# A decoder step with 16 pairs of experts: an earlier third weight load, an interleaved tail, and a table of tokens built in four column strips

## What was changed

- Sync issues the loads of pair 2 directly after the last store of normed rows to `hd`; the waits for the table, the plan and the first gather are gone. For this the routing data leaves the third slot for the space behind the normed rows, and the logits have a buffer of their own.
- The table: the marks of the 32 blocks (`pair_hot`) are now the stationary operand and the marks of the rows (`row_hot`) stream. Choice g goes to column strip g % 4, so that four partial tables lie one under the other in 128 partitions. VectorE copies them to SBUF, and one more product with four stacked unit matrices adds the strips and turns the table.
- The tail: every tile of `yd` has a buffer of its own and is fetched without waiting for an earlier one; `WG` is loaded in two halves of columns, the second after two of the fetches. TensorE no longer waits for the last output block before it turns the embeddings, and ScalarE waits for the last-but-one store only where there are spare blocks. The rows are turned without their norm; the norm's factor is the scale of the sigmoid. The projections of the embeddings, the turns and the gate's products are interleaved, and the last norm of a tile stands right after its two halves.

The diff without the moves of the logits and the semaphores' names:

```diff
...
@@ -1359,22 +1358,22 @@
     slots = [arena.at(0, [P, SLOT]), arena.at(SLOT, [P, SLOT]), arena.at(C_AT, [P, SLOT])]
     weights = [w.rearrange("p (e x) -> p e x", e=2) for w in slots]
     behind0, behind1, behind2 = arena.room(0, SLOT), arena.room(SLOT, 2 * SLOT), arena.room(C_AT, C_AT + SLOT)
-    yg = [behind0([P, 2, D]) for _ in range(2)]
-    sq = behind0([P, NTILE, D])
+    yg = [behind0([P, 2, D]) for _ in range(NTILE)]
+    sq = behind0([P, 2, D])
     wproj = behind1([P, 2, D])
     pin = behind1([P, NTILE, PLE])
     gf = behind1([P, D])
     pT = behind1([P, 2, T])
     PP = behind1([P, NTILE, D])
     WG = behind2([P, KD, D])
-    xn = [behind2([P, D]) for _ in range(2)]
     sgp = [behind2([P, 512]) for _ in range(2)]
     hTn = arena.at(HT2_AT, [P, KD, T])
     cst, wr, gffn, gple, bias = kept
     c_ = lambda name: cst[:, CONST2[name][0]:CONST2[name][0] + CONST2[name][1]]
     ident = c_("ident")
-    routing = arena.room(C_AT, C_AT + SLOT)
+    routing = arena.room(HT2_AT, C_AT)
     row_hot = routing([P, 10, P])
+    stacked, strips = routing([P, NPAIR]), routing([P, P])
     rt = routing([P, 2860])
     keep = shared["keep"]
     at = [0]
...
@@ -1437,11 +1436,14 @@
     def load_down(sp, w, pair, done):
         sp.dma_start(weights[w][:, :, 4096:6144], weights_of("expert_down", pair).rearrange("e (p k) m -> p e (k m)", k=2)).then_inc(done, 16)
 
+    def load_gate_half(sp, q):
+        sp.dma_start(WG[:, :, 512 * q:512 * q + 512], a["w_ple_gate"][0].rearrange("(p k) m -> p k m", k=KD)[:, :, 512 * q:512 * q + 512]).then_inc(S["gate_weights_loaded"], 16)
+
     def projected(g):
 
         n, q = g // 2, g % 2
         if n < NTILE - 1:
-            return bank[2 + g % 4][0:ROWS[n], :]
+            return bank[2 + g % 2][0:ROWS[n], :]
         return bank[2][NSM * q:NSM * q + NSM, :]
 
     def tile_rows(x, n):
@@ -1455,9 +1457,6 @@
             sp.wait_ge(x_normed, NTILE + n + 1)
             for i in range(2):
                 sp.dma_start(hd[i * T + n * P:i * T + n * P + ROWS[n], :], HN[0:ROWS[n], n, :]).then_inc(S["x_stored"], 16)
-        sp.wait_ge(S["table_ready"], 1)
-        sp.wait_ge(S["plan_ready"], 1)
-        sp.wait_ge(rows_gathered[0], 16)
         load_gate_up(sp, 2, 2, gate_up_loaded[2])
         load_down(sp, 2, 2, down_loaded[2])
 
@@ -1476,7 +1475,7 @@
         sp.dma_start(wproj, a["w_ple_proj"][0].rearrange("(k p) m -> p k m", p=P)).then_inc(S["embeddings_loaded"], 16)
         sp.dma_start(gf, a["norm_final"].partition_broadcast(P)).then_inc(S["final_gain_loaded"], 16)
         sp.wait_ge(S["block_ready"], E_PAIRS - 1)
-        sp.dma_start(WG, a["w_ple_gate"][0].rearrange("(p k) m -> p k m", k=KD)).then_inc(S["gate_weights_loaded"], 16)
+        load_gate_half(sp, 0)
 
         extra = sp.value_load(inb[0:1, :], min_val=0, max_val=NOV)
         sp.wait_ge(S["block_ready"], E_PAIRS)
@@ -1492,9 +1491,9 @@
             sp.wait_ge(rows_stored[k], 16 * (E_PAIRS // 2))
         sp.wait_ge(S["extra_y_free"], extra + E_PAIRS)
         for n in range(NTILE):
-            if n >= 2:
-                sp.wait_ge(S["row_added"], 2 * n - 2)
-            sp.dma_start(yg[n % 2][0:ROWS[n]], yd.rearrange("(i t) d -> t i d", i=2)[n * P:n * P + ROWS[n]]).then_inc(rows_fetched[n % 2], 16)
+            sp.dma_start(yg[n][0:ROWS[n]], yd.rearrange("(i t) d -> t i d", i=2)[n * P:n * P + ROWS[n]]).then_inc(rows_fetched[n], 16)
+            if n == 1:
+                load_gate_half(sp, 1)
         for n in range(NTILE):
             sp.wait_ge(S["y_ready"], n + 1)
             dst = o["y_prompt"][0, n * P:(n + 1) * P, :] if n < 4 else o["y_sample"].rearrange("b t d -> (b t) d")
@@ -1585,8 +1584,8 @@
 
         act.wait_ge(S["plan_ready"], 1)
         extra = act.value_load(inb[0:1, :], min_val=0, max_val=NOV)
-        act.wait_ge(rows_stored[0], 16 * (E_PAIRS // 2))
         with act.If(extra > 0):
+            act.wait_ge(rows_stored[0], 16 * (E_PAIRS // 2))
             with act.Fori(0, extra) as i:
                 act.wait_ge(S["gate_up_ready"], i + (E_PAIRS + 1))
                 A_(sg[0], bank[2][:, 0:DE], ACT.Sigmoid).then_inc(S["sigmoid_ready"], 1)
@@ -1597,36 +1596,42 @@
                 A_(yb[0][:, 0:512], bank[4], ACT.Copy)
                 A_(yb[0][:, 512:1024], bank[5], ACT.Copy).then_inc(S["block_taken"], 1)
 
-        for n in range(NTILE):
-            take_embedding(n)
-        for g in range(2 * NTILE):
-            take_projection(g)
-        for n in range(NTILE):
+        def square_row(n):
+            r = ROWS[n]
             act.wait_ge(S["row_added"], 2 * n + 2)
-            A_(sq[0:ROWS[n], n, :], X1[0:ROWS[n], n, :], ACT.Square, accum_out=ssq[0:ROWS[n], n:n + 1]).then_inc(squares_summed, 1)
+            A_(sq[0:r, n % 2, :], X1[0:r, n, :], ACT.Square, accum_out=ssq[0:r, n:n + 1]).then_inc(squares_summed, 1)
             act.wait_ge(mean_square_ready, 2 * NTILE + n + 1)
-            A_(ssq[0:ROWS[n], n:n + 1], ssq[0:ROWS[n], n:n + 1], ACT.Sqrt).then_inc(root_ready, 1)
+            A_(ssq[0:r, n:n + 1], ssq[0:r, n:n + 1], ACT.Sqrt).then_inc(root_ready, 1)
 
         def gate_sigmoid(g):
             n, r = g // 2, ROWS[g // 2]
+            act.wait_ge(S["rate_ready"], n + 1)
             act.wait_ge(S["gate_ready"], g + 1)
             if g >= 2:
                 act.wait_ge(S["emb_added"], g - 1)
-            A_(sgp[g % 2][0:r], two_halves(bank, g), ACT.Sigmoid).then_inc(S["gate_sigmoid_ready"], 1)
+            A_(sgp[g % 2][0:r], two_halves(bank, g), ACT.Sigmoid, scale=ssq[0:r, n:n + 1]).then_inc(S["gate_sigmoid_ready"], 1)
 
         def last_norm(n):
             r = ROWS[n]
             act.wait_ge(S["emb_added"], 2 * n + 2)
-            A_(sq[0:r, n, :], X1[0:r, n, :], ACT.Square, accum_out=ssq[0:r, n:n + 1]).then_inc(squares_summed, 1)
+            A_(sq[0:r, n % 2, :], X1[0:r, n, :], ACT.Square, accum_out=ssq[0:r, n:n + 1]).then_inc(squares_summed, 1)
             act.wait_ge(mean_square_ready, 3 * NTILE + n + 1)
             A_(ssq[0:r, n:n + 1], ssq[0:r, n:n + 1], ACT.Sqrt).then_inc(root_ready, 1)
 
+        for n in range(NTILE):
+            take_embedding(n)
+        for g in range(4):
+            take_projection(g)
+        square_row(0)
+        take_projection(4)
+        for n in range(1, NTILE):
+            square_row(n)
         for n in range(NTILE):
             gate_sigmoid(2 * n)
             gate_sigmoid(2 * n + 1)
-            if n:
-                last_norm(n - 1)
-        last_norm(NTILE - 1)
+            for g in ((5,), (6, 7), (8, 9), (), ())[n]:
+                take_projection(g)
+            last_norm(n)
 
     def vector(dve):
         v = nc.vector
@@ -1684,6 +1689,7 @@
             link(last)
             link(v.tensor_reduce(dst, EP, AX.X, ALU.add))
 
+        link(v.tensor_reduce(stacked, ident.rearrange("p (s b) -> p b s", s=4), AX.X, ALU.add))
         by_choice(base, bc(c_("slot0").unsqueeze(1), P, 5, 32))
         v.tensor_scalar(odd, base, float(ODD), float(CAP), ALU.is_ge, ALU.mult)
 
@@ -1725,8 +1731,10 @@
         link(v.tensor_scalar(eo, eo, float(E_PAIRS - 1), None, ALU.min))
         v.tensor_copy(ieo, eo)
         v.tensor_copy(inb, incl[:, 15:16]).then_inc(S["plan_ready"], 1)
+        dve.wait_ge(S["strips_summed"], 1)
+        v.tensor_copy(strips, bank[3][:, 0:P]).then_inc(S["strips_taken"], 1)
         dve.wait_ge(S["table_summed"], 1)
-        v.tensor_scalar(idxT[:, :], bank[3][:, 0:NPAIR], float(UNUSED), None, ALU.add).then_inc(S["table_ready"], 1)
+        v.tensor_scalar(idxT[:, :], bank[2][:, 0:NPAIR], float(UNUSED), None, ALU.add).then_inc(S["table_ready"], 1)
         def take_x(b):
             dve.wait_ge(S["rows_turned"], b + 1)
             for h in range(2):
@@ -1758,31 +1766,25 @@
                 dve.wait_ge(S["silu_ready"], i + (E_PAIRS + 1))
                 v.tensor_tensor(hid[0], sg[0], bank[2][:, DE:2 * DE], ALU.mult).then_inc(S["hidden_ready"], 1)
 
-        for n in range(NTILE):
+        def combine(n):
             r = ROWS[n]
-            dve.wait_ge(rows_fetched[n % 2], 16 * (n // 2 + 1))
+            dve.wait_ge(rows_fetched[n], 16)
             for i in range(2):
-                g = 2 * n + i
-                ins = v.scalar_tensor_tensor(X1[0:r, n, :], yg[n % 2][0:r, i], (p1, p2)[i][0:r, n:n + 1], X1[0:r, n, :], ALU.mult, ALU.add)
+                ins = v.scalar_tensor_tensor(X1[0:r, n, :], yg[n][0:r, i], (p1, p2)[i][0:r, n:n + 1], X1[0:r, n, :], ALU.mult, ALU.add)
                 ins.then_inc(S["row_added"], 1)
-                dve.wait_ge(S["row_added"], g + 1)
+                dve.wait_ge(S["row_added"], 2 * n + i + 1)
+
+        def rate(n):
+            r = ROWS[n]
             dve.wait_ge(squares_summed, 2 * NTILE + n + 1)
             v.tensor_scalar(ssq[0:r, n:n + 1], ssq[0:r, n:n + 1], 1.0 / D, RMS_EPS, ALU.mult, ALU.add).then_inc(mean_square_ready, 1)
             dve.wait_ge(root_ready, 2 * NTILE + n + 1)
-            link(v.reciprocal(ssq[0:r, n:n + 1], ssq[0:r, n:n + 1]))
```

(129 more changed lines are left out.)

## What the kernel has to compute

```python
def hier_moe(h, w_rg, b_rg, w_re, b_re, e_gate, e_up, e_down):
    # per token: top-1 of 4 groups, then top-2 of its 8 experts
    ...
    comb = jnp.sum(jax.nn.one_hot(eidx, N_EXPERTS, dtype=f32) * pe[..., None], axis=1)
    y = jnp.zeros(hf.shape, f32)
    for e in range(N_EXPERTS):                       # 32
        hid = jax.nn.silu(hf @ e_gate[e]) * (hf @ e_up[e])     # 1024 -> 256
        y = y + comb[:, e:e + 1] * (hid @ e_down[e]).astype(f32)  # 256 -> 1024
    return y.reshape(B, T, D).astype(h.dtype)

def decoder_layer(...):
    ...
    x = x + hier_moe(rmsnorm(x, lp['norm_ffn']), ...)
    h = rmsnorm(x, lp['norm_ple'])
    ple = jax.nn.sigmoid((h @ lp['w_ple_gate']).astype(f32)) * (p.astype(dt) @ lp['w_ple_proj']).astype(f32)
    x = x + ple.astype(dt)
...
y_prompt, y_sample = rmsnorm(xp, norm_final), rmsnorm(xs, norm_final)
```

## Where the time went without the edit

| | |
|---|---|
| device time, median of 3 (lowest, highest) | 957.95 us (956.95, 959.35) |
| the profiled execution's own time | 957.64 us |
| its span | 955.8 us |
| TensorE matmul busy | 834.3 us (87%) |
| VectorE busy | 333.6 us (35%) |
| ScalarE busy | 170.3 us (18%) |
| GpSimd busy | 106.2 us (11%) |
| mean granted TensorE clock, of full speed | 0.927 |
| bytes read from and written to device memory | 155.41 MB, 17.90 MB |

### Its profile

How to read it: one execution, slowest core, us unless ns; L and a number is a source line. 1 busy time by engine, 2 the same in 40 slices (tenths; PEclk the granted TensorE clock), 3 DMA queues, 4 the chain that set the end, 5 groups by cost and what they waited for, 6 DMA issues and landing times.

```text
span 955.8 us, 10963 instructions
## 1 busy us (share of the span) xinstructions
PE 834.3 (87%) x4636; PEld 534.2 (56%) x4636; DVE 333.6 (35%) x563; ACT 170.3 (18%) x303; POOL 106.2 (11%) x134
## 2 busy tenths in 40 slices
PE   4999999999989888989999973999787878856996
PEld 3877888788877776568755542333332323323442
DVE  4226666498014341445321254111010101114444
ACT  3214320000023310130001020011111010123244
POOL 0001364100200031200000002011101010000000
PEclk8999999999989979799999985999898999977998
DMA  9230222213420020033649212999999999871001
GB/s 257 72 88 23 67 66 86 70 51 110 111 67 2 3 67 23 28 67 138 223 175 395 88 56 82 421 419 419 421 419 421 421 421 423 329 266 57 1 35 58
DMA packets 69821, 165.99 MB, mean 174 GB/s; under 512 B 7818, under 2 KB 48086, under 8 KB 57349
## 3 DMA queue, kind: packets, MB, share of 16 engines
q1 hardware_dynamic: 63725, 151.52, 42.0%
q0 software_dynamic: 6048, 13.77, 4.7%
HBM read 155.41 MB, written 17.90 MB: 181 GB/s over the span
## 4 chain that ended last, share of the span: by engine, by line
PE 83%; DVE 5%; issue 5%; ACT 4%; DMA 2%; POOL 0%; SPq 0%; POOLq 0%; DVEq 0%; ACTq 0%
PE PB L985 36%; PE PB L1834 14%; PE PQ L1949 6%; PE PQ L1228 6%; PE PQ L1842 6%; PE PB L1827 2%; DMA yd<-arena,idxT 1%; PE PQ L1054 1%; PE PB L1917 1%; PE PQ L1202 1%; PE PB L1173 1%; PE PQ L1234 1%; PE PB L1253 1%; PE PQ L1942 1%; PE PQ L1917 1%
## 5 line engine op out<-in xcount | busy, mean ns | idle before, releaser
L985 PE MATMUL PB<-arena 128*128 128x272 f32 x1472 | 348.1, 398 | 6.7 <-ACT arena L551 1.8
L985 PEld LDWEIGHTS PB<-arena 128*128 128x128 f32 x1472 | 280.9, 193 | 70.9 <-ACT arena L551 3.7
L1834 PE MATMUL PB<-arena 128*64 128x512 f32 x512 | 129.4, 664 | 30.8 <-issue 28.6
L1834 PEld LDWEIGHTS PB<-arena 128*64 128x64 f32 x512 | 44.6, 152 | 104.5 <-issue 104.0
L1738 DVE TENSOR_TENSOR arena<-arena,PB 128x256 f32<-128x256 f32 x16 | 6.7, 421 | 201.4 <-ACT arena L1566 201.4
L1842 PE MATMUL PQ<-arena 128*64 128x512 f32 x256 | 58.4, 598 | 1.1 <-ACT arena L1570 1.1
L1228 PE MATMUL PQ<-arena 128*128 128x512 f32 x128 | 56.2, 595 | 1.6 <-DVE arena L870 1.6
L1949 PE MATMUL PQ<-arena 128*128 128x512 f32 x128 | 56.1, 598 | 0.0
L1949 PEld LDWEIGHTS PQ<-arena 128*128 128x128 f32 x128 | 24.5, 194 | 29.5 <-issue 29.4
L1228 PEld LDWEIGHTS PQ<-arena 128*128 128x128 f32 x128 | 23.9, 190 | 29.8 <-issue 27.7
L1511 POOL DMA_INDIRECT yd<-arena,idxT x16 | 16.0, 1002 | 212.6 <-ACT arena L1577 202.7
(11 more groups left out here) (330 smaller groups left out, 829.5 us busy)
## 6 DMA issues: line engine op xcount, KB each, us to landing
arena<-in_expert_gate SPq DMA_DIRECT2D x16, 2048.0 KB, 29.3
arena<-in_expert_up SPq DMA_DIRECT2D x16, 2048.0 KB, 34.8
arena<-in_expert_down SPq DMA_DIRECT2D x16, 2048.0 KB, 35.2
arena<-in_w_in SPq DMA_DIRECT2D x34, 512.0 KB, 4.1
arena<-in_x_prompt SPq DMA_DIRECT2D x8, 512.0 KB, 11.1
arena<-in_w_out SPq DMA_DIRECT2D x1, 4096.0 KB, 13.8
hd<-arena SPq DMA_DIRECT2D x8, 512.0 KB, 3.6
arena<-in_w_ple_gate SPq DMA_DIRECT2D x1, 4096.0 KB, 15.2
```

Source lines behind the costliest of these rows:

```text
L985: last = pe.matmul(PB[n % 2][:, h, 0:HT], w, x[:, h * HT:(h + 1) * HT], start=(k == 0), stop=(k == len(ops) - 1))
L1834: last = pe.matmul(bank[2][64 * e:64 * e + 64, :].rearrange("p (q f) -> p q f", q=2), xgT[x][:, k, 64 * e:64 * e + 64], gu, start=(k == 0) ...
```

## Timing with the edit

New time over old: 0.9878, so faster.

| | before | after |
|---|---|---|
| median device time, 4 runs each, same chip (lowest, highest) | 958.02 us (956.95, 959.35) | 947.70 us (944.97, 950.05) |
| ratio, 95% interval | | 0.9878 [0.9846, 0.9910] |
| profiled execution, span | 957.64, 955.8 us | 949.53, 947.7 us |
| mean granted clock in it | 0.927 | 0.933 |

By the ratio 11.7 us of 958 were gained (8.6 to 14.7); the medians alone differ by 10.3 us. The forecast was 27.

The account below looks back on a forecast made before the run. DMA was taken to bound the experts, TensorE the tail once started. From 957.95 us, 7 us for experts and table and a net 20 us for the tail gave 931 us, 8 times in 10 between 921 and 943.

Parts of the forecast that it names:

- Experts 7 us: Experts stage: the early load of pair 2 gains 5 us and the table's strips 2 us, in all about 7 us.
- the 2 forecast: Table before the experts: products shrink from 4.46 to about 1.5 us, less 1 us for copy and product: 2 us.
- The first gate product 30 us sooner: Tail: first gate product about 17 us after the last store's start at 833.3 us, instead of 47: 30 us less.
- Back come 11 us: Tail: five projections between the gates 7 us, wait for sums in VectorE's list about 2, lower clock 2.
- The last norms lose 1 us: End of the tail: the last norms after the sample's gate product get 1 us shorter.
- The strongest way to be slower: Tail: ScalarE and VectorE stall eight gate products by 4 us or more, TensorE at 1.2 GHz: 964 us; slower 0.03.

## Review

### Why the prediction had the direction right and the size wrong

The forecast was 931 us (921 to 943), 27 us less than before; 947.7 us was measured, a gain of 11.7 us (8.6 to 14.7).

**The main cause of the gain** is that the gate's products start 25 us sooner (24.8). Before, the embeddings' turns and projections (about 20 us) and the norm's own steps stood between the last-but-one store and the first gate product, which started 43.7 us after the last down products. After, they run during the store and between the gate's products, and that start comes after 18.9 us. 16.6 us of this are given back further on, so the tail as a whole gains 8.3 us in the traces; the stage ahead of it gains 4.1 us. With the early load and the strips alone and the old tail, 6.3 us (4.3 to 8.4) of the 11.7 were gained. That leaves 5.4 us to the new tail by the runs, an estimate from two ratios and good to some 4 us; the traces, two thirds to one third, and the runs, about half and half, agree only within that.

**Where the forecast's 27 us went.** In the traces, by its own terms: experts and table 2.9 us less than forecast, the start of the gate's products 5.2, what comes back behind it 3.6, the end 3.0. These are 14.7 us. The mixer's end, 4.3 us later, is no term of it.

**"Experts 7 us": the mechanism was right, the size a little off.** DMA does bound the experts: 70 us after the last logits the changed kernel had moved 2.2 MB more than the kernel before, the lead was the same 175 us later, and at 420 GB/s it is worth 5.3 us. By just that the last pair's first products started sooner (247.7 against 253.0 us after the last logits). The table gave 1.3 us of the 2 forecast (from logits to the ready table 20.7 us before, 19.5 us after): the products went from 4.46 to 1.71 us, but a copy, one more product and the handovers took back about 1 us, and VectorE builds the stacked unit matrices besides. The forecast gave the early load 15 us of transfer and 2 us of gathers moved out of the stream, less 12 us in which DMA now idles: 5 us. Taken out again alone, it cost 3.1 us. The 2 us of gathers are the likely difference: with the late load 0.82 of the 1.36 MB of the first five gathers had moved when the load had brought its first 0.08 MB, so these were never in its way, and 15 - 12 = 3 us are left. No run isolates this. Then the clock took a share: the last gate and up products ran at a mean clock of 0.70 after a pause of 3.7 us and took 10.0 us, so 4.1 us were left.

The Trainium skill, page "TensorEngine Tiling (Array Packing)", section "When to Use Tiling", advises to swap the operands and use four column tiles where the streaming side has 32 columns. The trace agrees with it: 20 instructions took 4.46 us before and 1.71 us after, both at a granted clock of 0.50. How much of that is the strips and how much the smaller stationary operand stays open: the weight loads beside them, 128 columns wide before and 32 after, took 4.34 us and 1.28 us.

**"The first gate product 30 us sooner": 24.8 us.** The failed step, and the largest single error, is its starting point. The forecast counted 17 us from "the last store's start at 833.3 us". That store was the last but one; the last starts 5.2 us later (838.45 us before, 838.6 us after), because the last down products end only at 836.5 and 836.6 us. From there it took 16.9 us, but the 17 are in part luck: the store took 4.2 us, not 7, and fetch (5.5 us) and sum, turn and one projection (7.0 us) took 12.5, not 10. The trace of the kernel before had a last store of 9.0 us; the 13.5 us that the forecast halved were the other's. The reason given for the short store, that only half of the gate's weights competes with it, carries little: with both halves ahead of it the store took 7.7 us, the first gate product came 3.4 us later and the end 3.3 us later in the trace, and not measurably later in the runs.

**"Back come 11 us": 14.6 us.** The five projections cost 7.2 us, as forecast (7). The wait for VectorE was put at 2 us and the clock at 2 us; they were 4.9 and 2.8 us. VectorE took the turned rows of tile 1 only after the sums of all five tiles, each of which takes 4.4 us, since between the sum and the norm's factor lie a square on ScalarE (1.25 us), a root and four handovers, for which VectorE waits. The forecast saw this order but did not count it out tile by tile: five times 4.4 us behind the first fetch is 22 us, and behind them stand a table reload, a sigmoid, two steps of VectorE and the taking of the rows itself, 4.8 us more. The third tile's fetch is not what bound it: VectorE waited 0.3 us for it. With the rows of tile 1 taken after the third tile's sums and nothing else changed, the kernel took 942.0 us, a ratio of 0.9806 [0.9753, 0.9858]; in the trace the wait was gone, the product took 6.87 us in place of 9.65, and the tail was 6.6 us shorter. Wait and clock together were 7.7 us where 4 had been forecast, so this position in one engine's list explains 3.7 us of the shortfall, less than the wrong store (5.2).

**"The last norms lose 1 us": they cost 2.0 us more.** Moving the fourth tile's norm ahead of the fifth tile's sigmoid was read as less work behind the last product. But its square root takes the sigmoid's table out of ScalarE, and the reload (1.28 us) starts only when the last gate product is ready. With the norm put back behind the sigmoids no reload was needed there, and that stretch was 9.7 us in place of 11.4. The move alone does not explain it: before, the same reload also followed a square root, but ran during the product (at 942.55 us, the product ended at 946.3) and cost nothing. What holds it back now, perhaps the added wait for the norm's factor ahead of the wait for the product, stays open. And even without the reload's 1.28 us the stretch would be 10.1 us, an estimate, longer than the 9.4 before and not 1 us shorter: the table load for the root (1.28 us, at 942.33 us) now stands alone between the fifth tile's square and its root, where before it ran beside VectorE's sums for that tile. The Trainium skill, page "ScalarE: Activation LUTs", section "What ACT_TABLE_LOAD costs", puts a switch at 1,283 ns of load and about 1,380 ns of drain. The trace has the 1.28 us; the next activation starts 0.01 us after it, and no drain of that size shows there.

**Not in the forecast: the mixer.** In the profiled execution it ended 4.3 us later, though its instructions are the same but for where the logits lie. This hides in the traces' difference of 8.1 us; the stages behind it gain 12.4, close to the 11.7 us of the runs. For chance speak the runs of the kernel before, from 957.0 to 963.3 us on one chip, and the place where it arises (the granted clock around 290 us, 1.00 or 0.5 to 0.7 for the same instructions). Against it speaks that a second trace of the kernel before had its last logits at 566.0 us again, and six with the moved logits between 567.3 and 572.4. Whether the change has a part in it stays open.

**"The strongest way to be slower"**, a stall of 4 us at every gate product, did not come: only the third one waited, once.

### What to carry to other kernels

When work is moved out of the way of a product, follow the in-order list of every engine that feeds it: here the product that started 25 us sooner met a list of five sums, and moving two instructions up in it gave another 7 us (6.6 in the trace). Name the last instance of a repeated step by its number before counting from it; two stores of the same line stood in the trace, and the sum hung on the wrong one. Before moving a function of another table ahead of one that the end waits for, look in the trace where the reload stands: inside the wait for the product, where it is free, or behind it.

### What the runs showed that was not expected

- The granted clock after a pause decides as much as the pause. The last gate and up products took 7.1 us after pauses of 2.0 to 2.1 us in four traces, 10.0 to 10.1 us after pauses of 3.7 and 3.8 us in two others, and in two traces of the kernel before 8.8 us, after 2.3 and 3.8 us. A load that comes sooner can so be worth less at the end than at the start of the product.
- The same instructions of the mixer ran at a granted clock of 1.00 or of 0.51 to 0.70 between 290 and 298 us, from one execution to another, which moves what lies behind: 8 us at 0.70 hold 2.4 us less work than at 1.00, of the 4.3 us by which these two traces differ there. A single trace's difference of 4 us in a kernel like this needs a second trace, or points that cut it into stages.
